# A four-layer decoder step on eight cores: ScalarE, VectorE and GpSimd in orders of their own, banks by planned time, a beginning laid anew

## The edit

ScalarE, VectorE and GpSimd no longer walk the list in its own order: each walks it sorted by the start that the planner gives to the part on this engine (`ordered`), and the planner puts a part into an earlier free gap where it fits and the function tables there are the right ones (`fit`); eight kinds of parts are fences that nothing passes. TensorE and SyncE keep the list's order. The time of a hop is now told by engine, and banks are handed out in the order of their planned release. At the beginning the first block of x is loaded ahead of the constants, in eight slices, the other weights wait for x, the order of the first layer's weights is another, and mixer A waits for its own block of the norm where it waited for the last. All loads and stores of x have a semaphore for each of the eight slices. The reciprocal root of the norm stays in its PSUM bank, where it went to the SBUF buffer `g1`.

```diff
@@ -319,9 +319,13 @@
 }
 WAYS = {k: [[(x[0], float(x[1:])) for x in way.split()] for way in w.split("|")] for k, w in WAYS.items()}
 SETS = dict([(k, LN_EXP) for k in ("nfin", "p4", "k3", "e4", "d3")] + [(k, SILU_TANH) for k in ("lorb", "pt", "e1", "a3", "m1", "vz")])
-HOP = 0.2
+HOPS = dict(P=0.2, A=0.13, V=0.15, G=0.15)
+DRAIN = 0.1
+BANKT = 0.01
+FENCES = ("init", "even", "wopen", "evenout", "oddload", "evenload", "odd", "finish")
 SWITCH = 1.28
 LOAD = 14.0
+FIRST, ARRIVE = 5.0, 1.2
 PASSED = 10.0
 
 
@@ -368,7 +375,12 @@
 
     def banks(self, n):
 
-        return len(self.open_banks) >= n
+        if len(self.open_banks) < n:
+            return False
+        if BANKT:
+            self.open_banks.sort(key=lambda b: self.left.get(b, 0.0))
+            self.since = max(self.since, self.left.get(self.open_banks[n - 1], 0.0) - BANKT)
+        return True
 
     def bank(self):
         return self.turn(self.open_banks.pop(0))
@@ -376,31 +388,61 @@
     def leave(self, *banks):
 
         self.open_banks += [b[0] for b in banks]
-        self.left.update((b[0], max(self.at["A"], self.at["V"])) for b in banks)
+        self.left.update((b[0], self.ended) for b in banks)
 
     def step(self, k, since=0.0, small=False, **kw):
 
         work = sum(w for way in WAYS.get(k, ()) for x, w in way if x == "P") * (0.3 if small else 1)
         if work:
-            self.keep(since + HOP)
-            at = max(since + HOP, self.at["P"])
+            self.keep(since + HOPS["P"])
+            at = max(since + HOPS["P"], self.at["P"])
             self.array.append((at, at + work, SHARE.get(k, 0.92)))
         kw["k"] = k
         kw["i"] = len(self.steps)
         self.steps.append(kw)
         ends = [since]
+        kw["at"] = {}
         for way in WAYS.get(k, ()):
             t = since
             for x, w in way:
-                t = max(t + HOP, self.at[x]) + (0.3 * w if small else w)
-                if x == "A" and SETS.get(k, self.tables) != self.tables:
-                    self.tables = SETS[k]
-                    t += SWITCH
-                self.at[x] = t
+                w = 0.3 * w if small else w
+                if x == "P":
+                    start = max(t + HOPS[x], self.at[x])
+                    self.at[x] = start + w
+                    t = self.at[x] + DRAIN
+                else:
+                    start, t = self.fit(x, t + HOPS[x], w, SETS.get(k) if x == "A" else None)
+                kw["at"].setdefault(x, start)
             ends.append(t)
         t = max(ends)
-        kw["t"] = t
+        for x in "AVG":
+            if x not in kw["at"]:
+                kw["at"][x] = max(self.floor[x], since, self.called)
+        if k in FENCES:
+            for x in "AVG":
+                end = max([kw["at"][x]] + [b for a, b, f in self.busy[x]])
+                kw["at"][x] = self.floor[x] = end
+        kw["t"] = self.ended = t
         return kw
+
+    def fit(self, x, t, w, funcs):
+
+        spans = self.busy[x]
+        t = max(t, self.floor[x])
+        had = self.tables if not spans else spans[0][2]
+        for j, (a, b, f) in enumerate(spans):
+            if a - t >= w and (funcs is None or funcs == had):
+                spans.insert(j, (t, t + w, had))
+                return t, t + w
+            t, had = max(t, b), f
+        if funcs is not None and funcs != had:
+            had = funcs
+            w += SWITCH
+        spans.append((t, t + w, had))
+        self.tables = had if x == "A" else self.tables
+        self.at[x] = t + w
+        del spans[:-40]
+        return t, t + w
 
     def keep(self, until):
 
@@ -442,6 +484,11 @@
 
         self.open_slots.append(slot[0])
         self.load()
+
+
+def ordered(steps, x):
+
+    return sorted(steps, key=lambda s: s["at"][x])
 
 
 class Stream:
@@ -497,7 +544,7 @@
     held = None
     for k in range(9):
         if k < 8:
-            yield from until(P, lambda: P.at["P"] >= LOAD * (tb + 1) if first else P.did("oadd", L - 1, tb, k))
+            yield from until(P, lambda: P.at["P"] >= FIRST + ARRIVE * (8 * tb + k) if first else P.did("oadd", L - 1, tb, k))
             if k == 0:
                 bank = P.turn(("px", "py")[tb % 2])
             kw = dict(L=L, tb=tb, kk=k, ps=bank, b=P.turn("b%d" % (k % 2)), first=first)
@@ -509,7 +556,7 @@
             st = P.step("nmm", P.since, tb == NTB - 1, **held)
             yield P.called if k < 8 else st
         held = kw
-    st = P.step("nfin", P.since, tb == NTB - 1, L=L, tb=tb, ps=bank, g1=P.turn("g1"))
+    st = P.step("nfin", P.since, tb == NTB - 1, L=L, tb=tb, ps=bank)
     P.past["hT", L, tb] = st["t"]
     yield st
 
@@ -892,7 +940,8 @@
 
     for g in range(4):
         for tb in range(NTB):
-            yield from until(P, lambda: P.has(L, ("a", g)) and P.did("hT", L, NTB - 1), lambda: P.lock is None and P.claims == 0)
+            yield from until(P, lambda: P.has(L, ("a", g)) and P.did("hT", L, tb) and P.did("even", L),
+                             lambda: P.lock is None and P.claims == 0)
             P.lock = "mixA"
             yield from gen_mixA(P, L, g, tb)
             P.past["mixA", L] = P.past.get(("mixA", L), 0) + 1
@@ -1056,12 +1105,12 @@
     P.idle = 0
     P.step("init")
     even = ["lora", ("b", 0), ("b", 1), ("a", 0), "z", ("a", 1), ("b", 2), ("b", 3), ("a", 2), ("a", 3), ("out", 0), ("out", 1)]
+    begin = ["lora", ("a", 0), ("b", 0), ("b", 1), ("a", 1), "z", ("b", 2), ("b", 3), ("a", 2), ("a", 3), ("out", 0), ("out", 1)]
     odd = ["v", ("c", 0), ("c", 1), ("uz", 0), ("uz", 1), ("out", 0), ("out", 1)]
-    for tb in range(2):
-        P.step("xload", L=-1, tb=tb)
+    P.step("xload", L=-1, tb=1)
     P.step("evenload", L=0)
     for L in range(4):
-        P.want(L, *(even if L % 2 == 0 else odd))
+        P.want(L, *(begin if L == 0 else even if L % 2 == 0 else odd))
     lay(P, [Stream(1.7, gen_first(P))] + [s for L in range(4) for s in (even_streams(P, L) if L % 2 == 0 else odd_streams(P, L))])
     P.step("finish")
     return P.steps
@@ -1422,22 +1471,21 @@
         if k_ == "nsq":
             L, tb, k = s["L"], s["tb"], s["kk"]
             n = TBS[tb][1]
-            act.wait_ge(prior(s["b"]), ("xl", -1, tb) if s["first"] else ("xn", L - 1, tb, k))
+            act.wait_ge(prior(s["b"]), ("xl", -1, tb, k) if s["first"] else ("xn", L - 1, tb, k))
             A(out=M.b[k % 2][:, 0:n], in_=M.xb[tb % 2][:, k, 0:n], func=AF.Square).then_inc(*B.on("act_norm", ("sq",) + s["b"]))
         elif k_ == "nfin":
             n = TBS[s["tb"]][1]
             table(LN_EXP)
-            act.wait_ge(("ps",) + s["ps"], prior(s["g1"]))
-            rstd = M.g1[:, 0:n]
-            chain("act_norm", ("rstd", i),
-                  (rstd, M.ps[s["ps"][0]][:, 0:n], dict(func=AF.Ln, scale=1.0 / D, bias=1e-6), [over(s["ps"])]),
+            act.wait_ge(("ps",) + s["ps"])
+            rstd = M.ps[s["ps"][0]][:, 0:n]
+            chain("act_norm", ("rstd", i), (rstd, rstd, dict(func=AF.Ln, scale=1.0 / D, bias=1e-6), []),
                   (rstd, rstd, dict(func=AF.Exp, scale=-0.5), []))
         elif k_ == "even":
             L = s["L"]
             act.wait_ge(*[("prow", L - 1, g) for g in range(4)] + [("ochunkv", L - 1), ("oconv", L - 2), ("oshift", L - 2)] if L else [])
         elif k_ == "wopen":
             L = s["L"]
-            act.wait_ge(("hT", L, 3), ("hT", L, 4), *[("xs", L - 1, tb) for tb in (3, 4)] if L else [])
+            act.wait_ge(("hT", L, 3), ("hT", L, 4), *[("xs", L - 1, tb, k) for tb in (3, 4) for k in range(8)] if L else [])
         elif k_ == "lora":
             L, tb = s["L"], s["tb"]
             act.wait_ge(s["held"])
@@ -1692,16 +1740,16 @@
             for k in range(8):
                 w = M.fnw[:, k:k + 1] if L == 4 else (M.prm[:, L // 2, PE_NORM + k:PE_NORM + k + 1] if L % 2 == 0 else
                                                       M.po[:, L // 2, PO_NORM + k:PO_NORM + k + 1])
-                dve.wait_ge(("xn", L - 1, tb, k) if L else ("xl", -1, tb))
-                stt(out=x[:, k, 0:n] if L == 4 else M.hT[:, k, span(tb)], in0=x[:, k, 0:n], scalar=w, in1=M.g1[:, 0:n],
+                dve.wait_ge(("xn", L - 1, tb, k) if L else ("xl", -1, tb, k))
+                stt(out=x[:, k, 0:n] if L == 4 else M.hT[:, k, span(tb)], in0=x[:, k, 0:n], scalar=w, in1=M.ps[s["ps"][0]][:, 0:n],
                     op0=ALU.mult, op1=ALU.mult).then_inc(
                         *B.on("dve_norm", ("yo", tb, k) if L == 4 else None, ("hT", L, tb) if k == 7 else None,
-                              over(s["g1"]) if k == 7 else None))
+                              over(s["ps"]) if k == 7 else None, ("hTk", L, tb, k)))
         elif k_ == "oadd":
             L, tb, dblk = s["L"], s["tb"], s["dblk"]
             n = TBS[tb][1]
             x = M.xb[tb % 2][:, dblk, 0:n]
-            dve.wait_ge(("ps",) + s["ps"], ("xl", L, tb))
+            dve.wait_ge(("ps",) + s["ps"], ("xl", L, tb, dblk))
```

(44 more changed lines are left out.)

## What the kernel has to compute

```python
D_MODEL, BATCH, SEQ, DEPTH, DEC_BATCH, DEC_SEQ = 1024, 8, 2048, 4, 128, 8     # heads 8 x 64, widths 512, chunk 128

def rmsnorm(x, g):
    x32 = x.astype(jnp.float32)
    y = x32 * lax.rsqrt(jnp.mean(x32 * x32, axis=-1, keepdims=True) + RMS_EPS)
    return (y * g.astype(jnp.float32)).astype(x.dtype)
...
def wkv7_scan(r, decay, k, v, kk, a, S0):
    def step(S, inp):
        r_t, w_t, k_t, v_t, kk_t, a_t = inp
        sa = jnp.einsum('bhij,bhj->bhi', S, -kk_t)
        S = (S * w_t[:, :, None, :] + sa[..., None] * (kk_t * a_t)[:, :, None, :]
             + v_t[..., None] * k_t[:, :, None, :])
        return S, jnp.einsum('bhij,bhj->bhi', S, r_t)
...
def even_layer(...):
    proj = h @ w_in                                    # 1024 -> 4224 columns
...
    conv_out, new_conv = short_conv(a_c * a_h, conv_hist, conv_w)
    y_a = a_b * conv_out * jax.nn.silu(a_z)            # mixer A
    shifted, new_shift = token_shift(shift_in, shift_prev, shift_mu)
...
    y, new_wkv = wkv7_scan(rh, heads(decay), kh, vh, kk, ah, wkv_state)      # mixer B
...
    y_b = y * jax.nn.silu(b_z)
    out = jnp.concatenate([y_a, y_b], axis=-1) @ w_out
...
def odd_layer(...):
    proj = h @ w_in                                    # 1024 -> 2560 columns
    pooled, new_pool = pool_mix(p, pool_hist, past_len)    # windows 2, 4, 8, 16
    y_c = jnp.einsum('btgc,gcd->btgd', pooled, pool_w)...
    y_c = y_c * pool_scale * jax.nn.silu(c_z)
...
    mixed = jnp.einsum('gts,bnsgc->bntgc', w_s, vc) + spatial_b[:, :L].T[:, :, None]
    y_d = u * mixed.reshape(Bsz, T, D_WIDTH) * jax.nn.silu(d_z)
    out = jnp.concatenate([y_c, y_d], axis=-1) @ w_out
...
for layer in range(DEPTH):          # even_layer for 0 and 2, odd_layer for 1 and 3
    hp = rmsnorm(xp, norm_w[layer]); hs = rmsnorm(xs, norm_w[layer])
...
    xp = xp + op
    xs = xs + osm
y_prompt = rmsnorm(xp, final_norm_w)
y_sample = rmsnorm(xs, final_norm_w)
```

## Baseline

| | |
|---|---|
| median of 3 runs | 2444.55 us (2432.45 to 2496.69) |
| profiled execution | 2431.46 us; span of its slowest core 2430.3 us |
| TensorE busy | 1970.9 us (81%), 23399 matmuls |
| VectorE busy | 1353.1 us (56%), 2669 instructions |
| ScalarE busy | 1266.9 us (52%), 2603 instructions |
| GpSimd busy | 370.2 us (15%) |
| TensorE busy, 0 to 50 us and 50 to 120 us | 8.91 us and 44.02 us |
| chain that ended last | PE 55%, ACT 17%, DVE 13%, issue 11%, DMA 4% |
| mean granted TensorE clock of the cores | 0.877 to 0.891 |

### One profiled run, no edit

The page is one execution under the profiler, slowest core; times in us unless marked ns, Lnnn a source line. Parts: engine busy times, 40 slices in busy tenths (PEclk is TensorE's granted clock), DMA queues, the critical chain, the costliest instruction groups (busy, mean ns, idle before and its releaser), DMA issues.

```text
span 2430.3 us, 63456 instructions; the slowest of 8 cores (2416.3 to 2430.3 us)
## 1 busy us (share of the span) xinstructions
PE 1970.9 (81%) x23399; PEld 1164.8 (48%) x23399; DVE 1353.1 (56%) x2669; ACT 1266.9 (52%) x2603; POOL 370.2 (15%) x474
## 2 busy tenths in 40 slices
PE   2687787787888798889988878778877878888897
PEld 1344554555454554444434455455544545444443
DVE  1366565555655545655555556554555664475665
ACT  2566565655656545552254655556465665466323
POOL 0022122122222200000001222221322221000000
PEclk9898898888898799988797779888889989999998
DMA  7111000210101244512252010011100022452305
GB/s 172 44 19 19 2 2 6 51 36 28 19 3 19 37 148 148 143 38 39 71 172 52 2 20 2 2 34 40 36 10 19 3 41 89 149 153 75 61 14 214
DMA packets 63936, 135.83 MB, mean 56 GB/s; under 512 B 6928, under 2 KB 18448, under 8 KB 60048
## 3 DMA queue, kind: packets, MB, share of 16 engines
q1 hardware_dynamic: 57584, 94.79, 11.8%
q0 software_dynamic: 6048, 36.98, 8.8%
HBM read 126.69 MB, written 42.04 MB: 69 GB/s over the span
## 4 chain that ended last, share of the span: by engine, by line
PE 55%; ACT 17%; DVE 13%; issue 11%; DMA 4%; ACTq 0%; DVEq 0%; POOL 0%; SPq 0%; POOLq 0%
PE p L1087 34%; ACT L1389 3%; ACT work L1415 3%; DVE hT L1696 3%; PE p L1109 3%; PE p L1346 2%; PE p L1181 2%; PE py L1109 2%; PE p L1192 2%; DMA work<-xT 1%; PE p L1318 1%; ACT work L1509 1%; DMA work<-xd 1%; ACT work L1405 1%; ACT work L1426 1%
## 5 line engine op out<-in xcount | busy, mean ns | idle before, releaser
L1087 PE MATMUL p<-hT,ws 128*128 128x512 bf16 (+2 forms) x4176 | 882.3, 371 | 91.3 <-DVE work L1666 16.2
L1087 PEld LDWEIGHTS p<-hT,ws 128*128 128x128 bf16 x4176 | 397.1, 106 | 493.9 <-issue 268.8
L1389 ACT ACT_TABLE_LOAD x201 | 257.9, 1283 | 4.7 <-PEq L2210 1.1
L1426 ACT ACTIVATE work<-work 128x512 bf16<-128x512 f32 (+1 forms) x200 | 105.4, 560 | 154.3 <-DVE work L1705 66.1
L1109 PE MATMUL p<-cb 128*128 128x128 bf16 x1987 | 162.2, 244 | 14.4 <-DMA cb<-consts 9.1
L1087 PE MATMUL p<-yTa,ws 128*128 128x512 bf16 (+1 forms) x640 | 148.9, 357 | 16.4 <-DVE work L1705 10.0
L1109 PEld LDWEIGHTS p<-cb 128*128 128x128 bf16 x1987 | 142.6, 111 | 31.1 <-issue 21.5
L2092 POOL TENSOR_TENSOR Hp<-Hsum,eend 128x128 f32<-128x128 f32 x128 | 64.8, 506 | 580.2 <-DVE Hsum L1827 573.9
L1405 ACT ACTIVATE work<-p,prm 128x512 f32<-128x512 f32 (+1 forms) x130 | 81.6, 628 | 135.4 <-PE p L1087 102.1
L1087 PE MATMUL p<-yTb,ws 128*128 128x512 bf16 (+1 forms) x640 | 148.8, 357 | 0.0
L1705 DVE TENSOR_TENSOR work<-work,p 128x512 f32<-128x512 f32 (+1 forms) x160 | 92.8, 604 | 85.7 <-PE p L1087 58.0
(11 more groups left out here) (189 smaller groups left out, 3676.9 us busy)
## 6 DMA issues: line engine op xcount, KB each, us to landing
xd<-work SPq DMA_DIRECT2D x96, 256.0 KB, 2.4
work<-xd SPq DMA_DIRECT2D x12, 2048.0 KB, 10.5
work<-xT SPq DMA_DIRECT2D x8, 2048.0 KB, 10.8
ws<-w_even POOLq DMA_DIRECT2D x14, 1024.0 KB, 9.6
ws<-w_odd POOLq DMA_DIRECT2D x14, 1024.0 KB, 9.1
yT<-work SPq DMA_DIRECT2D x32, 256.0 KB, 2.1
ws<-w_even POOLq DMA_DIRECT2D x8, 768.0 KB, 7.7
Hs<-swkv SPq DMA_DIRECT2D x8, 512.0 KB, 3.6
```

The costliest lines, as they stand in the source:

```text
L1087: ins = mm(M.ps[ps[0]][:, cols], lhsT=M.WS[slot[0]][:, w0 + k * 128:w0 + (k + 1) * 128], rhs=src(k, sl), start=k == 0, stop=k == 7)
L1389: e.add_instruction(mybir.InstLoadActFuncSet(name=M.nc.get_next_instruction_name(), engine=mybir.EngineType.Activation, act_func_set_id=fu ...
L1426: A(out=M.b[k % 2][:, 0:n], in_=M.xb[tb % 2][:, k, 0:n], func=AF.Square).then_inc(*B.on("act_norm", ("sq",) + s["b"]))
```

## Forecast, written ahead of the run

TensorE was taken to bound the kernel where it has work, busy 1970.9 of 2430.3 us, the rest waiting. The sum was 2444 - 18 - 25 - 45 = 2356 us, range 2285 to 2430.

## On the chip

Faster: a run takes 5.5% less time than it did.

The changed kernel took 2294.06 us (median of 4 runs, 2291.47 to 2354.82) against 2441.19 us; the ratio is 0.945, with an interval of 0.941 to 0.949. By the medians it is 147 us faster (a quotient of 0.940), by the ratio 134 us, where 88 us were forecast. The highest time of each kernel is a slow run, in which cores had a lower granted clock, and the ratios and clocks given here are of the fast runs alone. The experiments ran in sets on other chips, where the kernel before took 2409 to 2430 us in the median, so they are compared by their ratio to the kernel before in the same set.

The account below looks back on a forecast made before the run.

Parts of the forecast that it names:

- the term that got the fewest words: After 120 us: banks in order of planned release take out a few more waits; no size of its own within 45 us.
- The beginning: First 120 us: x loaded earlier and mixer A starting sooner gain 43 us together.
- 18 us for x arriving early: Start of the chain: first block of x, loaded alone in eight slices, all there by about 17 us; 18 us off.
- 25 us for mixer A starting on its first block: First 120 us: some 136 matmuls, 50 us, move ahead into filler and waits; half counted, 25 us.
- The gaps and orders: After 120 us: ScalarE's and VectorE's parts in planned gaps remove waits, maybe some table loads; within the 45 us.
- the waits in the rest of the kernel: After 120 us: 8 to 9% of 524 us of idle and filler goes, 45 us, by gaps and banks.
- a few more: After 120 us: waits taken out by banks in order of planned release; no separate size within the 45 us.
- The clock: Whole kernel: the array's clock should stay about where it is; no gain counted.
- The way to the other side: ScalarE and VectorE: misplaced parts block ready ones, 109 us more, giving 2510 us; chance of over 2% slower 0.08.

## Looking back

### Why the prediction was right in its range and wrong in its terms

The time, 2294 us, lies in the range given (2285 to 2430) and on the side forecast. The gain was 147 us by the medians where 88 us were forecast, and it came from the term that got the fewest words. That the time fell into the range is in part luck: of the terms, one was seven times too large, one was given to the wrong carrier and too small, and one was put at nothing.

**The cause.** What makes the changed kernel faster is the rule by which the planner hands out PSUM banks: sorted by planned release, and to no part before that release. With this rule alone taken out of the changed kernel (banks first in, first out, at once), the ratio to the kernel before went from 0.945 to 0.997. TensorE takes its parts strictly in the order of the list. In the plan without the rule 453 banks were given to a part while the engine that empties them was planned to need longer, 762 us in sum; with the rule there are none, and the planner puts another stream's part there. Idle time and filler together, the time in which TensorE has none of the kernel's products to do, were 777.9 us without the rule and are 677.1 us with it. The waits of TensorE for two of ScalarE's lines that empty banks (exponentials and logarithms, and the tanh of the decay) were, over all its lines, 61 us without the rule (40.0 and 21.0) and 63 us in the kernel before (34.5 and 28.9); with it they are some 12 us.

**What is not shown.** These waits are a sign of the rule and not the measure of its worth: with the rule alone put into the kernel before they were 13 us, and the ratio was 0.988. Taking the rule out changes the whole plan, also the orders in which ScalarE, VectorE and GpSimd walk it, which then rest on planned times that leave out the waits for banks; a kernel without the rule and with these engines in the list's order was not run. So how much of the 5.2 points between 0.945 and 0.997 is waiting at banks, and how much is the rest of the plan, stays open.

**What the rule needs.** Alone on the kernel before it gave 0.988; with the planner's new hop times as well (0.13 and 0.15 us for 0.2, and 0.1 us after each product) 0.959. The hop times without the rule were not tried on the kernel before; the changed kernel without the rule has them and stood at 0.997. In the changed kernel the old hop times cost nothing (0.946), so other parts of the change can stand in for them. Which ones is open: slices of x with the norm's root in PSUM took the bank rule alone from 0.988 to 0.975, with overlapping intervals.

**The beginning, 43 us forecast: mis-sized.** The forecast took 18 us for x arriving early and 25 us for mixer A starting on its first block. With the beginning put back as it was, the ratio was 0.947 beside 0.945, about 6 us. The first block of x did arrive as forecast: ScalarE had squared it by 19.3 us, before by 42.4. But the first normalised product came at 35.8 us instead of 44.6, 9 us earlier and not 18, since VectorE, in order, stood 15.2 us for a load of states that lies in its order ahead of the norm. That wait was in the trace before, 37.9 us long, but hidden behind the long load of x. Mixer A did move ahead: projections in the first 120 us went from 16.0 to 45.2 us of work, and layer 1 opened 18 us earlier than with the old beginning. In the layers after it that lead was given back.

**The gaps and orders: the wrong carrier.** The forecast gave 45 us to the waits in the rest of the kernel, first to planned gaps for ScalarE and VectorE and saved table loads, and "a few more" to the banks. With the beginning worth some 6 us, the rest brought about 130 to 140. With all three engines back in the list's order the ratio was 0.946, so the orders carry nothing in this plan; what the gaps do to TensorE's order was not tried by itself. Table loads went from 201 to 205. The share that was called "a few more" is the condition for the whole gain. The 45 us were also a share of too small a sum: after 120 us the array had 392 us idle and 216 us of filler, 608 us, where the forecast counted the larger of two groups of filler and had 524.

**The clock: forecast to stay where it was, and it rose.** The mean granted clock went from 0.877 to 0.891 by core to 0.926 to 0.939, and on the profiled cores the time at 1.2 GHz fell from 494 to 274 us. The kernel's own products took 110.5 us less (1725.3 to 1614.8 us), for which the forecast had nothing. Some 21 us of it, an estimate, is not the plan's: the profiled core of the kernel before spent 275 us at 0.81 of the full clock and that of the changed kernel 162, and 113 us at 0.81 are 21 us of full clock lost.

More filler is not what makes the clock pay. Filler made half as many again in the kernel before raised the clock from 0.891 to 0.905 to 0.907 to 0.920 on one chip, and the time by 0.8%. Filler cut to two thirds in the changed kernel left the ratio at 0.942. Beside the changed kernel with its engines in the list's order, on the same chip, filler and idle time fell from 685 to about 622 us and the products rose from 1593 to about 1645: filler brings back in clock nearly what it costs. The bank rule and the hop times in the kernel before raised the clock to 0.940 to 0.946; beside the rule alone (0.910 to 0.916) the products took 77 us less, and filler and idle time 17 us more. In the changed kernel the rule was worth 101 us of filler and idle time and 11 us of products. Why the gain shows up in the one place here and in the other there is not shown.

The Trainium skill, TensorE: Matmul & The Clock Gate, in "HAM oscillation — how this bites in real kernels", tells of a kernel whose array waits between bursts of matmuls and starts each next burst at half rate. Layer 0, into which no time at 0.81 falls, agrees: the array was idle 181.7 of 870.5 us at a mean clock of 0.88 before, and 134.0 of 819.2 us at 0.92 after. The same page, in "A second HAM failure mode: psum-queue depth-cycling", tells of a kernel whose array idles shortly between groups of matmuls that cycle through banks, and whose clock swings. That the waits at banks found here act in this way is not shown: with the rule alone in the kernel before they were gone as well, and the clock was 0.910 to 0.916.

**The way to the other side**, planned times so wrong that parts in gaps block ready ones, did not come about in the changed kernel: the own orders and the list's order took the same time.

### What to carry to other kernels

In a schedule laid ahead of time for an engine that runs in order, a resource is free when its last reader ends, not when its release is written into the list; hand out buffers by that time, and let a part that would wait for one go behind the others. Test a bundle of changes by undoing each in the changed kernel and by adding each to the old one: the bank rule looked like 5.2 points by the first and 1.2 by the second, and only the pair showed that it needs a partner. A wait that goes away is not yet time gained: the waits for the two bank lines went from 63 to 13 us where the time fell by 1.2%. Look at products, filler and idle apart before a higher clock is called a gain, since filler can raise the clock and pay for it in full.

### What the runs showed of the hardware

The end of the changed kernel's first profile ran denser and yet slower than the same stretch on another chip, with the same plan for TensorE and the other engines in the list's order: 241.5 us against 221.8 us from the last norm ahead of layer 3 on. The windows (length, busy us and count by engine, clock, DMA), the changed kernel first:

```profile
2050.40:2291.90 241.50, 227.42 (x1251) 113.14 (x1251) 141.91 (x264) 81.84 (x166) 4.28 (x7) 0.85 0.33 91
```

```profile
2056.40:2278.20 221.80, 204.20 (x1291) 108.43 (x1291) 144.41 (x270) 83.41 (x172) 3.88 (x7) 0.97 0.33 99
```

Within it, 100 us of the changed kernel, 10 us of the same core, and the 100 us in the kernel with two thirds of the filler:

```profile
2100.00:2200.00 100.00, 97.75 (x516) 47.67 (x515) 59.40 (x108) 24.15 (x52) 2.15 (x4) 0.81 0.17 34
```

```profile
2150.00:2160.00 10.00, 10.00 (x40) 4.13 (x38) 5.82 (x10) 2.47 (x5) 0.00 (x0) 0.81 0.00 0
```

```profile
2100.00:2200.00 100.00, 92.73 (x568) 48.44 (x578) 62.49 (x116) 23.16 (x50) 2.96 (x5) 0.97 0.13 26
```

With this core's array 98% busy the granted clock was 0.81, a level of its own between 1.2 and 2.4 GHz, and not a mean of the two: it is the same in windows of 10 us. The Trainium skill, TensorE: Matmul & The Clock Gate, "Seeing it yourself", names a peak-current limit that holds a whole die at 13/16 of the clock once three of its cores run dense matmuls. The level agrees; the die does not: in the same window two cores of each die had 0.81 and the other two 0.98 to 1.00, all of them 94 to 98% busy (length, busy us by engine, clock; cores 0, 2, 4 and 6 of the changed kernel):

```profile
2100.00:2200.00 100.00, 96.86 (x529) 48.80 (x537) 59.58 (x108) 22.04 (x49) 2.16 (x4) 0.81 0.14 27
...
2100.00:2200.00 100.00, 96.23 (x645) 51.49 (x644) 70.11 (x131) 31.00 (x69) 2.74 (x5) 1.00 0.20 38
...
2100.00:2200.00 100.00, 97.61 (x576) 50.75 (x574) 55.62 (x105) 19.68 (x44) 2.91 (x5) 0.81 0.15 26
...
2100.00:2200.00 100.00, 93.90 (x625) 51.02 (x636) 66.67 (x122) 26.25 (x56) 2.98 (x5) 0.98 0.16 34
```

Neighbouring cores share it: cores 0 and 1, and 4 and 5, have it here, cores 2 and 3 had 0.79 and 0.80 from 1900 to 2050 us, when the others had 0.94 to 0.95, and cores 6 and 7 never. In the kernel before six cores had 0.78 to 0.81 between 1100 and 1250 us, and cores 0 and 1 from 2240 to 2320. It is not of the first chip alone: in the kernel before with the bank rule, slices and the root in PSUM, on another chip, cores 0, 1, 6 and 7 had 0.81 from 1100 to 1170 us and the other four 0.98 (core 0):

```profile
1100.00:1170.00 70.00, 69.55 (x333) 32.60 (x337) 44.45 (x80) 15.31 (x35) 1.57 (x4) 0.81 0.09 18
```

So the last stretch's 8 us more than in the kernel before (241.5 against 233.0 us) are probably the clock's and not the plan's; that was not tried by itself.

A filler product of 128 columns took 222 to 252 ns from its start to its end in the mean of the groups, but such products overlap: by busy time one took 78 ns before and 72 ns after, and the 3135 and 4741 of them made up 10% and 15% of the span.
